# Attention of the second prompt tile placed behind the first tile's expert dot products

**Profiler page.** The page is one execution under the profiler, slowest core; times in us unless marked ns, Lnnn a source line. Parts: engine busy times, 40 slices in busy tenths (PEclk is TensorE's granted clock), DMA queues, the critical chain, the costliest instruction groups (busy, mean ns, idle before and its releaser), DMA issues.

```text
span 2625.9 us, 31456 instructions
## 1 busy us (share of the span) xinstructions
PE 1837.9 (70%) x11629; PEld 1208.7 (46%) x11629; DVE 1092.6 (42%) x1948; ACT 417.1 (16%) x944; POOL 705.5 (27%) x600
## 2 busy tenths in 40 slices
PE   5899999988889953676739898674343306565574
PEld 2577777868868952565735565221111202211120
DVE  2200002515674497766670007316877870000014
ACT  0100000122272221435310110201100100000021
POOL 1000000000010024434363223345643662232234
PEclk9999999999999975877869999767656556777686
DMA  9999997444037689999999999999999999999998
GB/s 384 346 327 326 347 326 235 128 110 147 11 110 238 204 285 415 413 412 412 413 419 413 419 415 418 411 406 382 394 393 391 404 390 388 341 422 421 421 419 361
DMA packets 285414, 894.06 MB, mean 340 GB/s; under 512 B 26407, under 2 KB 160603, under 8 KB 212115
## 3 DMA queue, kind: packets, MB, share of 16 engines
q0 software_dynamic: 78384, 569.78, 53.5%
q1 hardware_dynamic: 178962, 296.36, 32.1%
q10 hardware_dynamic: 27916, 25.95, 3.0%
HBM read 883.35 MB, written 17.21 MB: 343 GB/s over the span
## 4 chain that ended last, share of the span: by engine, by line
DMA 40%; PE 34%; DVE 11%; POOL 6%; issue 4%; SPq 3%; ACT 1%; DVEq 0%; POOLq 0%; PEldq 0%; ACTq 0%
DMA sb_ring<-in_peer_u_dram,sb_dist 18%; DMA sb_ring<-in_peer_v_dram,sb_modT 18%; PE ps L426 14%; POOL sb_ring L2741 6%; DVE sb_ring L2186 4%; PE ps L2657 4%; PE ps L213 3%; PE ps L1938 2%; SPq L1429 2%; DMA sb_ring<-in_w_ada_dram 2%; SPq L1428 1%; PE ps L2369 1%; PE ps L777 1%; PE ps L787 1%; PE ps L2406 1%
## 5 line engine op out<-in xcount | busy, mean ns | idle before, releaser
L2186 DVE SCALAR_TENSOR_TENSOR sb_ring<-sb_ring,sb_pT 128x2048 f32<-128x2048 f32 x264 | 603.1, 2292 | 233.5 <-DMA sb_ring<-in_peer_u_dram,sb_dist 189.7
L2741 POOL DMA_INDIRECT sb_ring<-in_peer_u_dram,sb_dist x256 | 393.2, 1536 | 540.5 <-DVE sb_ring L2186 369.8
L2657 PE MATMUL ps<-sb_ring,sb_xT 128*32 128x512 f32 x2048 | 337.2, 757 | 183.5 <-DMA sb_ring<-in_peer_v_dram,sb_modT 181.2
L2741 POOL DMA_INDIRECT sb_ring<-in_peer_v_dram,sb_modT x256 | 253.0, 988 | 553.7 <-PE ps L2657 528.2
L426 PE MATMUL ps<-sb_hT,sb_ring 128*128 128x264 f32 x1600 | 360.3, 387 | 0.0
L426 PEld LDWEIGHTS ps<-sb_hT,sb_ring 128*128 128x128 f32 x1600 | 302.7, 190 | 63.6 <-issue 12.6
L2657 PEld LDWEIGHTS ps<-sb_ring,sb_xT 128*32 128x32 f32 x2048 | 51.1, 121 | 406.8 <-DMA sb_ring<-in_peer_v_dram,sb_modT 351.2
L2485 PE MATMUL ps<-sb_ident,sb_ring 128*128 128x128 f32 x512 | 105.7, 365 | 135.7 <-DMA sb_ring<-in_cache_cmp_kv_dram 110.3
L2485 PEld LDWEIGHTS ps<-sb_ident,sb_ring 128*128 128x128 f32 x512 | 79.6, 187 | 159.6 <-DMA sb_ring<-in_cache_cmp_kv_dram 128.7
L1735 PE MATMUL ps<-sb_work,sb_pT 128*64 128x512 f32 (+1 forms) x96 | 68.2, 803 | 109.2 <-ACT sb_work L1613 107.2
L2539 ACT ACTIVATE sb_pT<-ps 128x256 f32<-128x256 f32 x256 | 127.4, 659 | 99.9 <-PE ps L2485 99.7
(11 more groups left out here) (613 smaller groups left out, 2390.2 us busy)
## 6 DMA issues: line engine op xcount, KB each, us to landing
sb_ring<-in_w_ada_dram SPq DMA_DIRECT2D x48, 2048.0 KB, 10.3
sb_ring<-in_w_in_dram SPq DMA_DIRECT2D x26, 2048.0 KB, 14.3
sb_ring<-in_peer_wq_dram SPq DMA_DIRECT2D x18, 1024.0 KB, 14.6
sb_ring<-in_cache_cmp_kv_dram SPq DMA_DIRECT2D x68, 256.0 KB, 12.5
sb_ring<-in_w_out_dram SPq DMA_DIRECT2D x8, 2048.0 KB, 8.8
sb_ring<-in_cache_cmp_kv_dram ACTq DMA_DIRECT2D x60, 256.0 KB, 10.6
sb_ring<-in_w_out_dram SPq DMA_DIRECT2D x14, 1024.0 KB, 9.5
sb_pT<-in_peer_wq_dram SPq DMA_DIRECT2D x14, 1024.0 KB, 17.0
```

What stands on the lines that cost most here:

```text
L2186: dve.scalar_tensor_tensor(R3(rows), R3(rows), 1.0, h2r[t] if t < NT else R3(h2w), ALU.mult, ALU.mult, accum_out=(dots if t < NT else dots ...
L2657: mm = pe.matmul(bank(G % 2)[32 * q:32 * q + 32, :], w, rows[:, 512 * q:512 * q + 512], start=j == 0, stop=j == last)
L2741: pool.indirect_dma_start(rbuf[e % NBUF], None, io["peer_u" if kind == "u" else "peer_v"][0], bass.IndirectOffsetOnAxis(index, 0)).then_in ...
```

**Timings so far.**

| quantity | before |
|---|---|
| time, median of 3 runs | 2629.49 us (2623.81 to 2630.97) |
| span of the profiled execution | 2625.9 us |
| PE busy | 1837.9 us (70%) |
| DVE busy | 1092.6 us (42%) |
| DMA moved | 894.06 MB, mean 340 GB/s |
| dot products of VectorE | 264, mean 2292 ns |

**Reference program.**

```python
def conditioned_layer(x, c, mixer, ...):
    sh1, sc1, g1, sh2, sc2, g2 = adaln(c, w_ada, b_ada)
    h = rmsnorm(x, norm_mix) * (1.0 + sc1[:, None]) + sh1[:, None]
    mixed, states = mixer(split_projection(h @ w_in))
    x = x + g1[:, None] * (mixed @ w_out)
    h = rmsnorm(x, norm_ffn) * (1.0 + sc2[:, None]) + sh2[:, None]
    x = x + g2[:, None] * peer_ffn(h, peer_wq, peer_keys, peer_u, peer_v)
    return x, states

def one_block(hb):                       # of peer_ffn
    q = (hb @ w_q).astype(f32).reshape(PEER_BLOCK, PEER_HEADS, 2, PEER_QDIM // 2)
    s = jnp.einsum('nhpd,pkd->nhpk', q, sub_keys.astype(f32))
    s_half, i_half = lax.top_k(s, PEER_TOPK)
    ...                                  # best pairs: expert numbers eid, scores best_s
    gate = jax.nn.softmax(best_s, axis=-1)
    act = jax.nn.gelu(jnp.einsum('nd,nhkd->nhk', hb.astype(f32), u_tab[eid].astype(f32)))
    out = jnp.einsum('nhk,nhkd->nd', gate * act, v_tab[eid].astype(f32))
```

**Change tried.** The 16 turns are split. The first tile's 8 stay where they were. The second tile's 8 run in the window: VectorE does the maxima of the first two ahead of the first dot product, then four dot products, and then each turn shares VectorE with two dot products. The output projection of tile 0 waits for 8 turns and for the gated delta-rule columns of tile 0 alone; those of tile 1 are gated in one instruction in `dve_samp_consts`. GpSimd copies the value rows to columns of `pT` that are dead by then, and writes the second tile's distances there. The first tile's query weight of every third head is loaded in two halves into strided columns. The compression on TensorE and ScalarE, and all pieces of its weight but the first, wait for the last late turn.

```diff
-        w2b, hpart, hidp, ckTp, cvp, cmpk = old(256), old(256), old(32), old(16), old(256), old(2 * CMP * 17)
+        w2b, hpart, hidp, ckTp, cvp, cmpk = old(256), old(256), old(32), pT[:, 4752:4768], pT[:, 4768:5024], old(2 * CMP * 17)
...
-        def dve_o_gate(dve, h):
-            dve.wait_ge(sem("o_normed"), HEADS)
-            dve.wait_ge(sem("z_ready"), 1)
-            dve.scalar_tensor_tensor(mix3[:, 8 + h, :], mix3[:, 8 + h, :], gnT, pT3[:, B_Z + h, :], ALU.mult, ALU.mult).then_inc(sem("delta_mixed"), 1)
+        def dve_o_gate(dve, lo, hi):
+            dve.scalar_tensor_tensor(mix3[:, 8:16, lo:hi], mix3[:, 8:16, lo:hi], gnT, pT3[:, B_Z:NBLK, lo:hi], ALU.mult, ALU.mult
+                                     ).then_inc(sem("delta_mixed"), 1)
...
-        score = [work[:, 4608:5128], work[:, 5128:5648], levels[:, 0:520]]
+        scores_at = [[work[:, 4608:5128], work[:, 5128:5648], levels[:, 0:520]],
+                     [work[:, 4608:5128], work[:, 5128:5648], work[:, 2048:2568]]]
+        score_of = lambda i: scores_at[i // HEADS][i % 3]
+        kept_rows = pT[:, 2112:3136].rearrange("p (t c d) -> p t c d", t=NT, d=HD)
+        dist_kept = pT[:, 3696:3952]
         PT = [v3(work, 5648 + 640 * i, 5, P) for i in range(2)]
         stat = [[cols(f"{n}{i}", 3) for i in range(3)] for n in ("top", "total")]
-        dist3, cdist3, cseen3 = v3(dist, 0, NT, T), v3(cdist, 0, NT, NCP), v3(cseen, 0, NT, NCP)
+        dist_of = [dist[:, 0:T], dist_kept]
+        cdist3, cseen3 = v3(cdist, 0, NT, NCP), v3(cseen, 0, NT, NCP)
+        value_rows = lambda t, kt, br, kh: kvr[:, kt, (6 if br == 0 else 10) + kh, :] if t == 0 else kept_rows[:, kt, 2 * br + kh, :]
...
+            pool.wait_ge(sem("cmpk_ready"), 3)
+            for kt in range(NT):
+                for br in range(2):
+                    pool.tensor_copy(kept_rows[:, kt, 2 * br:2 * br + 2, :], kvr[:, kt, 6 + 4 * br:8 + 4 * br, :]).then_inc(sem("rows_kept"), 1)
+            pool_distances(pool, sem("dist_kept"), 1)
...
+        def pe_late_att(pe):
+            pe.wait_ge(sem("keyscores"), HEADS)
+            pe.wait_ge(sem("rows_out"), 8)
+            pe.wait_ge(sem("rows_kept"), 4)
+            pe_att_scores(pe, HEADS)
+            pe_att_scores(pe, HEADS + 1)
+            pe_ids(pe, 0)
+            pe.wait_ge(sem("ids_ready"), 1)
+            for i in range(HEADS, N_ATT):
+                if i + 2 < N_ATT:
+                    pe_att_scores(pe, i + 2)
+                pe_att_turn(pe, i)
+                if i > HEADS:
+                    pe_att_out(pe, i - 1)
+            pe_att_out(pe, N_ATT - 1)
...
+        def act_late_att(act):
+            act_att_exps(act, HEADS)
+            act_att_exps(act, HEADS + 1)
+            for i in range(HEADS, N_ATT):
+                act_att_turned(act, i)
+                if i + 2 < N_ATT:
+                    act_att_exps(act, i + 2)
...
+        def dve_att_tops(dve, i):
+            c = sem("dve_steps")
+            t, h = divmod(i, HEADS)
+            nk = P * (t + 1)
+            s, top = score_of(i), stat[0][i % 3]
+            dve.wait_ge(sem("score_mm"), i + 1)
+            if i >= 3:
+                dve.wait_ge(sem("pt_T"), i - 2)
+            two = s[:, 0:2 * nk].rearrange("p (a k) -> p a k", a=2)
+            step(dve, c, dve.scalar_tensor_tensor(two, B1(dist_of[t][:, 0:nk], 2), -slope[h],
+                                                  bank(i % 2)[:, 0:2 * nk].rearrange("p (a k) -> p a k", a=2), ALU.mult, ALU.add))
+            step(dve, sem("score_read"), dve.scalar_tensor_tensor(s[:, 512:520], cdist3[:, t, :], -slope[h], cmp_scores(i),
+                                                                  ALU.mult, ALU.add))
+            dve.tensor_reduce(top[:, 1:3], two, AX, ALU.max)
+            step(dve, c, dve.tensor_reduce(top[:, 0:1], s[:, 512:520], AX, ALU.max))
+            step(dve, sem("top_ready"), dve.tensor_scalar(top, top, -1.0, None, ALU.mult))
+
+        def dve_att_scale(dve, i):
+            c = sem("dve_steps")
+            t, h = divmod(i, HEADS)
+            nk = P * (t + 1)
+            s, total = score_of(i), stat[1][i % 3]
+            dve.wait_ge(sem("exp_done"), 3 * (i + 1))
+            step(dve, c, dve.reciprocal(total, total))
+            step(dve, c, dve.tensor_tensor(total, total, gates[:, t * 24 + 3 * h:t * 24 + 3 * h + 3], ALU.mult))
+            two = s[:, 0:2 * nk].rearrange("p (a k) -> p a k", a=2)
+            dve.tensor_tensor(two, two, B2(total[:, 1:3], nk), ALU.mult)
+            dve.scalar_tensor_tensor(s[:, 512:520], s[:, 512:520], total[:, 0:1], cseen3[:, t, :], ALU.mult, ALU.mult).then_inc(sem("p_ready"), 1)
+
+        def dve_att_move(dve, i):
+            t, h = divmod(i, HEADS)
+            dve.wait_ge(sem("o_mm_att"), i + 1)
+            dve.tensor_copy(mix3[:, h, col(t)], bank(7)[:, 0:P]).then_inc(sem("o_moved"), 1)
...
-            pool.wait_ge(sem("o_mm_att"), N_ATT)
+            pool.wait_ge(sem("o_mm_att"), HEADS)
+            pool.wait_ge(sem("rows_kept"), 4)
...
+            dve_o_gate(dve, P, TC)
+            dve.wait_ge(sem("rows_kept"), 4)
...
+        ring_wq = lambda j: ring[:, j, :].rearrange("p (k c n) -> p k c n", k=KD, c=2)
+        wq_tile = [ring_wq(2), ring_wq(3), pT3[:, 20:52, P:T].rearrange("p (k c) n -> p k c n", c=2)]
         wq_sem = [full[2], full[3], sem("rest_in0")]
-        wq_full = lambda h: (items_before(2) + 32, items_before(3) + 32, 0)[h % 3] + 16 * (h // 3 + 1)
+        wq_full = lambda h: (items_before(2) + 32, items_before(3) + 32, 0)[h % 3] + (32 if h % 3 == 2 else 16) * (h // 3 + 1)
...
-                sp.dma_start(wq_tile[h % 3].rearrange("p (k n) -> p k n", k=KD), item_src(io["peer_wq"][0], 256 * h)).then_inc(wq_sem[h % 3], 16)
+                source = item_src(io["peer_wq"][0], 256 * h)
+                if h % 3 == 2:
+                    for c in range(2):
+                        sp.dma_start(wq_tile[2][:, :, c, :], source[:, :, c * P:(c + 1) * P]).then_inc(wq_sem[2], 16)
+                else:
+                    sp.dma_start(wq_tile[h % 3].rearrange("p k c n -> p k (c n)"), source).then_inc(wq_sem[h % 3], 16)
...
-            pe.wait_ge(sem("o_moved"), N_ATT)
-            pe.wait_ge(sem("delta_mixed"), HEADS)
+            pe.wait_ge(sem("o_moved"), HEADS)
+            pe.wait_ge(sem("delta_mixed"), 1)
...
+            dve_att_tops(dve, HEADS)
+            dve_att_tops(dve, HEADS + 1)
             dve_ids(dve, 0)
             dve_dots(dve, 0, 0, 4)
             dve_gates(dve, 0)
             dve.sem_inc(sem("work_clear"), 1)
-            dve_dots(dve, 0, 4, SLOTS)
+            for i in range(HEADS, N_ATT):
+                n = 4 + 2 * (i - HEADS)
+                dve_att_scale(dve, i)
+                if i + 2 < N_ATT:
+                    dve_att_tops(dve, i + 2)
+                dve_dots(dve, 0, n, n + 1)
+                if i > HEADS:
+                    dve_att_move(dve, i - 1)
+                dve_dots(dve, 0, n + 1, n + 2)
+            dve_att_move(dve, N_ATT - 1)
+            dve_dots(dve, 0, 20, SLOTS)
...
         def pe_rest(pe):
+            pe.wait_ge(sem("o_moved"), N_ATT)
+            pe.wait_ge(sem("delta_mixed"), 2)
...
-        w1_places = [v3(pT, SLOT, 9, P), hT3[:, :, 0:P], v3(work, 4608, 20, P), v3(work, D, 4, P), v3(work, 0, 15, P)]
+        w1_places = [hT3[:, :, 0:P], v3(pT, SLOT, 9, P), v3(work, 4608, 20, P), v3(work, D, 4, P), v3(work, 0, 15, P)]
...
+                if n_ == 1:
+                    sp.wait_ge(sem("o_mm_att"), N_ATT)
                 if n_ == len(w1_parts) - 1:
                     sp.wait_ge(sem("work_clear"), 1)
...
         def pe_cmp(pe):
+            pe.wait_ge(sem("score_read"), N_ATT)
+            pe.wait_ge(sem("pt_moved"), N_ATT)
...
             act_exp(act, 0)
+            act_late_att(act)
             act_cmp(act)
...
-            pe_ids(pe, 0)
+            pe_late_att(pe)
             pe_cmp(pe)
```

More of the change, by code:

```diff
@@ L1116, in full_at, with pool_distances @@
             eng.wait_ge(full[G % RING], full_base[G % RING] + 16 * (G // RING + 1))
+        def pool_distances(pool, c, t):
+            step(pool, c, pool.iota(dist_of[t], [[-1, T]], base=t * P, channel_multiplier=1, allow_small_or_imprecise_dtypes=True))
+            step(pool, c, pool.affine_select(out=dist_of[t], in_=dist_of[t], compare_op=ALU.is_ge, fill=FAR, base=t * P,
+                                             pattern=[[-1, T]], channel_multiplier=1))
         def pool_att_consts(pool):
             c = sem("att_consts")
+            pool_distances(pool, c, 0)
             for t in range(NT):
-                step(pool, c, pool.iota(dist3[:, t, :], [[-1, T]], base=t * P, channel_multiplier=1, allow_small_or_imprecise_dtypes=True))
-                step(pool, c, pool.affine_select(out=dist3[:, t, :], in_=dist3[:, t, :], compare_op=ALU.is_ge, fill=FAR, base=t * P,
-                                                 pattern=[[-1, T]], channel_multiplier=1))
```

(111 more changed lines are left out.)

**After the run.** Slower: a run takes 2.7% more time than it did.

The changed kernel takes 2698.09 us (median of 4 runs, 2693.62 to 2704.90) against 2626.65 us for the kernel before beside it (2623.25 to 2630.97): ratio 1.0272, 95% interval 1.0247 to 1.0297. It is slower by 71 us. Spans of the profiled executions: 2700.1 us after, 2625.9 us before.

The account below looks back on a forecast made before the run. It took full DMA engines (415 GB/s from about 980 us) as the bound. A 26 us earlier window is used up by the late turns, and 5 MB less moved costs 12 us: 2641 us, range 2618 to 2660.

Parts of the forecast that it names:

- That the time is set by the bytes still to move once the DMA engines are full: From about 980 us, nearly to the end, DMA is full (415 GB/s); only starting that flow earlier without thinning it gains.
- its own term: By 1024 us some 5 MB less has moved, as weight and page work come later: 12 us at 415 GB/s.
- The head start: Output projection starts about 30 us earlier, less 4 us new weight wait: window opens about 26 us earlier, near 945 us.
- The late turns: Second tile's eight turns on VectorE, each about 8.3 us with two dot products; twentieth dot near 1024 us, about 1021 before.
- The thinned flow: Some 3 MB of weight and pages from 945 to 980 us come later; 5 MB less moved by 1024 us, 12 us.
- The sum: Whole kernel: about 12 us slower, 2641 us, range 2618 to 2660; chances 0.2 faster, 0.25 same, 0.55 slower.
- The term that gave the direction: Some 5 MB less moved by 1024 us, 12 us at 415 GB/s, making the kernel slower.
- The way named for the other side: Late turns hide behind DMA time since six buffers keep the queue filled; about 15 of 26 us remain, 2614 us.

**Why the prediction was wrong.**

**The main cause.** The change holds 3 MB of the weight with which the sample's cache pages are compressed until the last late attention turn is over, at 1022 us. Before, about two thirds of it moved from 952 us on, in a stretch where the DMA engines still had room (286 GB/s from 952 to 981 us). Now it moves beside the gathers. The weight's rows are 512 bytes, the gathers' packets 7.3 KB, and the queues move about packet for packet (7417 to 6139 from 1022 to 1145 us), so the weight's queue gets 40 GB/s of 412. The weight, and the cache pages asked for behind it on the same queue, land at about 1143 us, and TensorE's work on the pages goes on there instead of at 1025 us. That is 118 us late. Some 16 us of it is won back by faster page work (307 us, 1143 to 1450, instead of 323, 1025 to 1348), and 32.5 us is the lead that the page work had on VectorE's dot products before. The rest, 70 us, moves the start of TensorE's sums of the v rows, which come after both, from 1381.6 to 1452.4 us. The kernel is 71 us slower. With the hold alone put into the kernel before, it took 2701.31 us (1.0269 times the time before); the changed kernel with the gathers stopped until the weight had landed took 2647.82 us, and with the weight read in long runs 2646.31 us.

The Trainium skill, "DMA: Bandwidth & Descriptors", section "Queues, rings and completion order", says that each DMA engine goes round the queues that have work for it and takes a packet from each. The packet counts above agree (7417 to 6139 in rows of 512 bytes, 2064 to 2051 with long runs). The section also speaks of packets of some 9 to 17 descriptors. What the profile counts as a packet here is one 512-byte row of the weight, since reading 48 pieces of 128 rows in long runs left 6144 packets fewer among those under 2 KB (158,586 instead of 164,730). The counts show turns of about equal numbers of such packets, and not how many go in one turn.

**That the time is set by the bytes still to move once the DMA engines are full.** This is the step that failed. It holds only as long as some gather is free to be issued. From 1350 to 1450 us the engines moved 263 and 105 GB/s, since the six buffers held v rows that TensorE could not sum before the page work was done, and GpSimd waited 98.5 us for a free one. That is 23.1 MB, 56 us at 415 GB/s. The forecast named the weight and the page work as coming later, but it priced them as bytes (5 MB, 12 us), and not as a chain that ends in the v sums and had 32.5 us to spare. The 56 us of idle engines, which the forecast put at nothing, and the 12 us of its own term make 68 of the 71. The sign stood in the trace of the kernel before: there a 960 KB piece of this weight took 40.8 us to land beside the gathers, and an 832 KB piece, in a pause of the gathers just ahead, 6.4 us.

**The head start.** Forecast 26 us up to the window and then 4 us for two maxima, so 22 us at the first dot product; measured 22.5 us (the maxima begin at 948.27 us) and 18.5 us (first dot product at 952.30 instead of 970.77 us). The output projection began 34 us earlier (783.0 instead of 817.0 us; forecast 30) and waited for its third weight item as forecast, 6.4 us in all instead of 4. It ended 23 us earlier; the other 5 us by which it took longer are not taken apart here. The two maxima took 4 us.

**The late turns.** Forecast 8.3 us a turn with two dot products (its own terms, 3.5 us and twice 2.3 us, make 8.1), and the twentieth dot near 1024 us; the steady turns took 7.7 us (970.87 to 978.54), and the twentieth dot ended at 1022.5 us against 1021.0 before. So the head start was used up there, as forecast.

**The thinned flow.** Forecast some 5 MB less moved by 1024 us, 12 us. The stretch 740 to 780 us moved 92 instead of 130 GB/s and 780 to 1020 us 252 instead of 266, together 4.9 MB or 12 us. The two runs that took most of the lateness away stayed 17.5 us (gathers stopped) and 16.0 us (long runs) above the kernel before. That is near this term, but no run here isolates it: with the gathers stopped their pause of 19 us is in it, and with long runs the page work still ended last, so that the v sums began at 1398.6 us, 17 us later than before.

**The sum.** The direction was right and the size was not: 12 us forecast, 71 measured, 2698 us against an upper end of 2660. The term that gave the direction makes up 12 of the 71 us, so the direction does not bear out the rest of the account. The way named for the other side, that the full buffers keep the queue filled, did not occur: the flow was 163 and 290 GB/s from 940 to 1020 us, with GpSimd waiting for dot products between the late turns.

**What to carry to other kernels.**

When work is moved into a stretch that another engine or queue fills, follow everything that the move holds back, not only the moved work: find where each held transfer is needed, how much time that chain has to spare, and only then count its bytes. A load of short rows that ran beside a gather of long ones got a share by packets here (40 of 412 GB/s). So keep such a load ahead of the gathers, stop them for it (19 us of pause gave back 50 us), or store it so that each partition reads a long run (52 us back; the run that showed this read the weight's rows in the wrong order, so the stored layout would have to change with it).

**What the runs showed of the hardware that was not expected.**

The 960 KB piece of the compression weight took 8.2 us to land with the gathers stopped, 37.6 us beside them in long runs, and 68.9 us beside them in rows of 512 bytes, the wait behind earlier pieces on the same queue included. The flow of all queues together was nearly the same in the last two, 408 GB/s (1020 to 1145 us) and 412 GB/s (1022 to 1145 us): the short rows cost the total almost nothing, and their own queue more than half of its rate (40 instead of 99 GB/s).
